# First columns formed after one row-block sum, transposed probabilities evacuated ahead of the exponentials, head squares on ScalarE

## The chip, the core and the metric

The kernel runs on one core of one Trainium2 chip. The metric is the device time of one execution in microseconds (us). The engines are TensorE (PE), VectorE (DVE), ScalarE (ACT), GpSimd (POOL) and SyncE (SP, which only issues transfers); they run side by side and meet through semaphores. Matrix products land in PSUM, in eight banks of 128 x 512 fp32.

## What is computed

One encoder layer on 512 tokens of width 1024, all in fp32. Cut to what matters here:

```python
mod = silu(c) @ w_ada + b_ada               # 6 rows of 1024: sh_a, sc_a, g_a, ...
h = layer_norm(x) * (1 + sc_a) + sh_a
na_q, na_k, na_v, d_q, d_k, d_v = split(h @ w_in)
# A) 8 heads of neighbourhood attention     -> o_na   (512 columns)
# B) 4 heads of differential attention: w = softmax(q1 k1) - lam * softmax(q2 k2); o = w @ v
o = o * rsqrt(mean(o * o, axis=-1) + 1e-5) * subln_g      # per head of 128 columns
o_diff = o * (1 - lambda_init)
x = layer_norm(alpha * x + (1 + g_a) * (concat(o_na, o_diff) @ w_out))
h = layer_norm(x) * (1 + sc_f) + sh_f
# PEER: 8 heads, top 16 of 128^2 experts each; rows of expert_down and expert_up gathered
x = layer_norm(alpha * x + (1 + g_f) * peer(h))
```

## The kernel before, in words

Every engine has one hand-written stream of instructions, and the semaphores keep them in step. There is no scheduler: the order in the code is the order on the engine. Four stages follow each other.

**The start.** The first four chunks of `w_ada` arrive as 16 transfers of 128 rows (`ada_rows`), eight for half 0 and eight for half 1. VectorE weighs them with silu(c) and adds them up, one row block at a time (`sum_rows(i, k)`, lines 1269 to 1281). When half `i` is summed, PE turns it into columns by small products with ones (`mod_columns(i)`, line 678), VectorE adds the bias and one (`mod_half(i)`, lines 1299 to 1305), and only then can ScalarE and VectorE form the modulated, transposed input `h_t` (line 1036 on ScalarE) that the products of the first input projection read (`first_proj`, line 692). In the loop of lines 1312 to 1319 `mod_half(0)` stands behind the third row block of half 1 (`n == KB + 2`). PE then computes eight partial products with blocks 0 to 3 of `h_t`, waits for the sums of half 1, and does `mod_columns(1)`.

**The projections.** PE multiplies `h_t` with six chunks of `w_in`; meanwhile VectorE sums the other chunks of `w_ada` (`sum_chunk`). The chunks go through five slots, and SP loads the next one when a slot is used up.

**The attention.** There are 32 units `a` (4 row tiles of 128 tokens by 8 units). Within a tile they alternate: a pair of neighbourhood heads ("near", two score maps of 256 columns) and one differential head (two maps of 512 columns). The groups of unit `a` are written in the order scores(a), probs_t(a-2), values(a-3). On PE that is: scores (line 762), transposes of the probabilities (`probs_t`, line 855), products with the values (line 665). VectorE adds the bias to each score map and takes the row minimum (line 1372), then does `finish_maps(a-1)` (lines 1498 to 1503: reciprocals of the sums, for differential heads the difference of the two maps, which the transposes wait for), then whatever is put between (layer norm steps of tile 0 in units 14 to 16, the choice of experts for two heads in units 21 to 31), then the scaled copy of values(a-3) into `mixed` (lines 1382 and 1387). ScalarE does the two exponentials of unit a (line 1010), **then** copies the transposed probabilities of unit a-2 out of PSUM (line 1070), which the values of a-2 wait for.

After the last unit of a tile (`LAST_UNIT`) VectorE squares the four differential heads (line 1394), sums (1395) and scales (1396); GpSimd adds the epsilon and takes the power -1/2 (lines 614 and 615); one unit later `scale_heads` (lines 1186 and 1189) applies it with four instructions and multiplies by `subln` with a fifth. PE's `mix_columns` (line 733) waits for it. Between the units PE has other work of tile 0: the output projection `out` (line 743) after units 12 and 13, `u_first` (725) and queries (717) after units 18 and 19, the key scores (751) after unit 20.

**The experts.** For each of 32 heads by 16 choices a row of `expert_down` and one of `expert_up` per token is gathered by GpSimd (line 655, 1024 gathers of 512 KB) into 8, later up to 20 places. VectorE does the dot products (line 1465), ScalarE the gelu (956) and diagonal matrices (1093), PE the weighted sums (904). Gathers 0 to 3 are issued before the attention ends; gather 4 waits until the values of the last unit are copied.

## Time and profile before

| | us |
|---|---|
| median of 3 runs | 1842.57 |
| lowest and highest | 1835.37, 1843.53 |
| the profiled execution, its own time | 1842.09 |
| its span in the trace | 1840.3 |

Busy time in the span: PE 1483.0 us, DVE 1120.7, ACT 430.7, POOL 989.8. In a timeline row the first number is the start of the work in us from the beginning of the span and the second its length; "x4" means four instructions merged, and the bracket at the end is the idle time of that engine before it and what ended it. A busy PE is not PE at its best: the column PEclk of the table of stretches gives the granted clock as a share of 2.4 GHz.

### The profile page before, as it was taken

To read this page: it belongs to the slowest core of one execution; us is meant where nothing else is said; L and a number is where in the kernel's file an instruction comes from. 1 tells how busy PE (TensorE), PEld (TensorE's weight loads), DVE (VectorE), ACT (ScalarE), POOL (GpSimd) and SP (SyncE) were. 2 spreads that over 40 slices of the span, in tenths; PEclk is the share of its full clock that TensorE was granted. 3 is DMA by queue.
4 is the path that set the end of the run, shared out by engine and by line. 5 is a ranking of instruction groups with operands and counts; after the bars stand their busy time and mean duration, and the time that the engine had idled before them with its cause. 6 is when DMAs were issued, how large, how long until landed. Compare 5 with 4: busy or idle time off the path is not lost.

```text
span 1840.3 us, 14465 instructions
## 1 busy us (share of the span) xinstructions
PE 1483.0 (81%) x4096; PEld 698.5 (38%) x4096; DVE 1120.7 (61%) x2748; ACT 430.7 (23%) x1083; POOL 989.8 (54%) x1053
## 2 busy tenths in 40 slices
PE   7999988798798888766887987877797877777775
PEld 5444456544443444222333434433343322222222
DVE  5541267877565566667666665746653756666843
ACT  3111334413222222212222222212120311112211
POOL 1000000466666566667666666666666666766663
PEclk8999998999999999999999998989888899998999
DMA  9956301699899999999999999999999899999996
GB/s 310 373 201 144 139 21 24 252 366 359 333 368 378 384 370 357 363 365 394 366 361 404 401 367 371 378 363 385 372 357 382 320 378 369 369 372 367 362 383 246
DMA packets 190885, 606.01 MB, mean 329 GB/s; under 512 B 30911, under 2 KB 31319, under 8 KB 190647
## 3 DMA queue, kind: packets, MB, share of 16 engines
q0 software_dynamic: 147456, 536.94, 76.6%
q1 hardware_dynamic: 42295, 65.34, 10.6%
q10 hardware_dynamic: 1056, 2.82, 0.5%
q8 instruction: 34, 0.56, 0.1%
q14 instruction: 44, 0.36, 0.1%
HBM read 601.68 MB, written 3.34 MB: 329 GB/s over the span
## 4 chain that ended last, share of the span: by engine, by line
PE 26%; DVE 18%; POOL 16%; issue 15%; DMA 12%; another core or an unknown queue 9%; ACT 3%; SPq 1%; DVEq 0%; POOLq 0%; ACTq 0%
POOL big L655 11%; PE pair L904 11%; PE pair L665 9%; DVE big L1465 6%; DMA big<-in_expert_up,expert_idx 6%; POOL region_v L655 5%; DMA big<-in_expert_down,expert_idx 3%; DVE region_v L1465 2%; PE pair L743 2%; DMA region_v<-in_expert_up,expert_idx 2%; PE pair L692 2%; PE pair L717 2%; DMA region_v<-in_expert_down,expert_idx 1%; SPq L506 1%
## 5 line engine op out<-in xcount | busy, mean ns | idle before, releaser
L904 PE MATMUL pair<-big 128*128 128x512 f32 x1460 | 736.5, 634 | 215.1 <-issue 87.9
L1465 DVE CUSTOM_DVE_ANT_0 big<-big,pair 128x1024 f32<-128x1024 f32 x363 | 438.7, 1219 | 186.4 <-DMA big<-in_expert_down,expert_idx 125.8
L904 PEld LDWEIGHTS pair<-big 128*128 128x128 f32 x1460 | 273.4, 199 | 591.9 <-issue 526.0
L655 POOL DMA_INDIRECT big<-in_expert_up,expert_idx x365 | 346.9, 950 | 231.0 <-issue 94.7
L655 POOL DMA_INDIRECT big<-in_expert_down,expert_idx x363 | 346.4, 954 | 139.2 <-issue 103.0
L904 PE MATMUL pair<-region_v,big 128*128 128x512 f32 x588 | 295.5, 626 | 72.7 <-DMA region_v<-in_expert_up,expert_idx 34.3
L1093 ACT ACTIVATE big<-ident,big 128x128 f32<-128x128 f32 x512 | 167.1, 391 | 306.5 <-issue 137.7
L1465 DVE CUSTOM_DVE_ANT_0 region_v<-region_v,pair 128x1024 f32<-128x1024 f32 x149 | 181.4, 1219 | 81.7 <-DMA region_v<-in_expert_down,expert_idx 62.9
L904 PEld LDWEIGHTS pair<-region_v,big 128*128 128x128 f32 x588 | 108.2, 197 | 219.3 <-issue 200.7
L655 POOL DMA_INDIRECT region_v<-in_expert_up,expert_idx x147 | 140.5, 956 | 87.2 <-issue 38.4
L655 POOL DMA_INDIRECT region_v<-in_expert_down,expert_idx x149 | 141.9, 952 | 57.4 <-issue 41.5
L614 POOL TENSOR_SCALAR small<-small 128x4 f32<-128x4 f32 (+1 forms) x6 | 1.4, 237 | 299.5 <-DVE small L1396 268.5
L665 PE MATMUL pair<-big 128*128 128x512 f32 (+1 forms) x368 | 151.0, 566 | 0.0
L717 PE MATMUL pair<-big 128*128 128x256 f32 (+1 forms) x640 | 144.3, 344 | 5.7 <-issue 3.8
L717 PEld LDWEIGHTS pair<-big 128*128 128x128 f32 x640 | 106.0, 194 | 97.7 <-issue 94.9
L956 ACT ACTIVATE big<-big 128x4 f32<-128x4 f32 x128 | 26.1, 204 | 476.1 <-issue 241.4
L1422 DVE SCALAR_TENSOR_TENSOR big<-big 128x4 f32<-128x4 f32 x128 | 28.5, 223 | 150.1 <-issue 71.6
L992 ACT ACTIVATE big<-pair 128x512 f32<-128x512 f32 (+2 forms) x74 | 33.4, 457 | 369.1 <-remote 269.4
L665 PEld LDWEIGHTS pair<-big 128*128 128x128 f32 x368 | 69.1, 192 | 79.9 <-issue 79.6
L743 PE MATMUL pair<-big 128*128 128x512 f32 x128 | 62.0, 594 | 5.2 <-issue 3.8
L1070 ACT ACTIVATE big<-pair 128x512 f32<-128x512 f32 (+2 forms) x54 | 35.3, 655 | 107.4 <-PE pair L665 99.7
L1010 ACT ACTIVATE big<-big,small 128x256 f32<-128x256 f32 (+1 forms) x64 | 38.8, 606 | 58.9 <-DVE small L1372 58.8
(150 smaller groups left out, 1072.3 us busy)
## 6 DMA issues: line engine op xcount, KB each, us to landing
big<-in_w_ada SPq DMA_DIRECT2D x8, 2048.0 KB, 21.8
big<-in_w_in SPq DMA_DIRECT2D x5, 2048.0 KB, 13.6
big<-in_w_query SPq DMA_DIRECT2D x5, 2048.0 KB
big<-in_w_ada SPq DMA_DIRECT2D x16, 512.0 KB, 12.7
big<-in_expert_up,expert_idx POOLq DMA_INDIRECT x365
big<-in_expert_down,expert_idx POOLq DMA_INDIRECT x363
big<-in_w_out SPq DMA_DIRECT2D x2, 2048.0 KB
big<-na_scr SPq DMA_DIRECT2D x24, 128.0 KB, 4.4
```

The lines of the kernel that those rows point to most:

```text
L655: nc.gpsimd.indirect_dma_start(places[place], None, (expert_down if kind == "down" else expert_up)[0], bass.IndirectOffsetOnAxis(expert_id ...
L665: last = nc.tensor.matmul(ps, a, b, start=(i == 0), stop=(i == len(pairs) - 1))
L692: last = nc.tensor.matmul(bank[b], h_t[:, k, b * P:(b + 1) * P], w_slot[ADA_FIRST][:, k, :], start=(k == 0), stop=(k == KB - 1))
L717: return nc.tensor.matmul(ps[:, 0:n * P], w_slot[query_slot(c, first)][:, k, b * P:(b + 1) * P], src, start=(k == 0), stop=(k == KB - 1))
L743: return nc.tensor.matmul(ps[:, :], src, w_slot[OUT_SLOT[s]][:, k, :], start=(k == 0), stop=(k == KB - 1))
L904: last = nc.tensor.matmul(pair[t % 2][:, s * HALF:(s + 1) * HALF], diag[:, j, :], places[place][:, s * HALF:(s + 1) * HALF], start=(h == 0 ...
L992: nc.scalar.activation(dst, ps, ACT.Copy).then_inc(act_evac, 1)
L1010: nc.scalar.activation(exps, raw, ACT.Exp, bias=row_min[:, slot:slot + 1], scale=-1.0, accum_out=row_sum[:, slot:slot + 1]).then_inc(exp_d ...
L1070: nc.scalar.activation(dst, ps, ACT.Copy, scale=scale).then_inc(act_evac, 1)
L1093: nc.scalar.activation(diag[:, j, :], ident[:, :], ACT.Copy, scale=weights[:, head % 2, j:j + 1]).then_inc(diag_done, 1)
L1422: v.scalar_tensor_tensor(out=weights[:, k, lo:lo + QUARTER], in0=gate_exps[:, k, lo:lo + QUARTER], scalar=gate_sum[:, k:k + 1], in1=acts[: ...
L1465: v.tensor_tensor_reduce(out=places[place], in0=places[place], in1=u_cur[:, :], scale=1.0, scalar=0.0, op0=ALU.mult, op1=ALU.add, accum_ou ...
```

## The change

It has four parts. At the start, `mod_half(0)` moves ahead of the second row block of half 1. In the attention, ScalarE copies the transposed probabilities of unit a-2 before the exponentials of unit a. The squares of the differential heads move from VectorE to ScalarE, one instruction per head that also sums its row. And `scale_heads` needs four instructions instead of five, since the factor 1 - lambda_init is multiplied into `subln` once, at the start. The epsilon and the 1/128 go to GpSimd's instruction. The first dot products now wait for the copy of the last values by a semaphore of their own.

```diff
-            for n, which in enumerate([heads, rows, rows, heads, heads]):
-                rsqrt(*which, n)
+            def head_norms(t):
+                pool.wait_ge(squares_ready, t + 1)
+                if t > 0:
+                    pool.wait_ge(mixed_ready, t)
+                link(nc.gpsimd.tensor_scalar(var4, head_squares[:, t % 2, :], 1.0 / P, LN_EPS, ALU.mult, ALU.add))
+                nc.gpsimd.tensor_tensor(rstd4, var4, neg_half, ALU.pow).then_inc(rstd_ready, 1)
...
+            def head_square(a):
+                t, u = ATT[a]
+                i = u - NA_PAIRS
+                act.wait_ge(dve_evac, EVAC[INDEX[("values", (a,))]][1])
...
+                last = nc.scalar.activation(square_out[:, i, :], mixed[:, t, u * P:(u + 1) * P], ACT.Square,
+                                            accum_out=head_squares[:, t % 2, i:i + 1])
+                if i == DIFF_HEADS - 1:
+                    last.then_inc(squares_ready, 1)
...
+            def probs_evacuated(a):
+                g = INDEX[("probs_t", (a,))]
+                act.wait_ge(pe_group, g + 1)
+                nc.scalar.activation(probs_t[:, a % 2, :, :].rearrange("p k s -> p (k s)"), bank_of(g), ACT.Copy)\
+                  .then_inc(act_evac, 1)
...
                 if kind == "scores":
                     a, m = args
+                    if m == 0 and a >= 2:
+                        probs_evacuated(a - 2)
...
+                if kind == "values":
+                    a, = args
+                    if a % len(UNITS) == len(UNITS) - 1:
+                        head_square(a)
+                    elif is_near(a) and a % len(UNITS) > 0:
+                        head_square(a - 1)
...
                 for i in range(DIFF_HEADS):
-                    last = v.tensor_scalar(o4[:, i, :], o4[:, i, :], rstd4[:, i:i + 1], 1.0 - LAMBDA_INIT,
-                                           ALU.mult, ALU.mult)
-                link(last)
-                v.tensor_tensor(o4, o4, subln[:, :].unsqueeze(1).to_broadcast([P, DIFF_HEADS, P]),
-                                ALU.mult).then_inc(mixed_ready, 1)
+                    last = v.scalar_tensor_tensor(out=o4[:, i, :], in0=o4[:, i, :], scalar=rstd4[:, i:i + 1], in1=subln[:, :],
+                                                  op0=ALU.mult, op1=ALU.mult)
+                last.then_inc(mixed_ready, 1)
...
             for n in range(2 * KB):
+                if n == KB + 1:
+                    mod_half(0)
                 sum_rows(n // KB, n % KB)
-                if n == KB + 2:
-                    mod_half(0)
...
-                    if u == LAST_UNIT:
-                        dve.wait_ge(dve_evac, EVAC[g][1])
-                        o = mixed[:, t, HALF:D]
-                        sq = ln_tmp[:, 0, 0:HALF]
-                        link(v.tensor_tensor(sq, o, o, ALU.mult))
-                        link(v.tensor_reduce(var4, sq.rearrange("p (h e) -> p h e", h=DIFF_HEADS), AX_X, ALU.add))
-                        v.tensor_scalar_mul(var4, var4, 1.0 / P).then_inc(var_ready, 1)
```

**VectorE in the start**, from the first row block of half 1 on, before and then after (`big`, `small` and `region_v` are SBUF arrays that hold many tiles, `pair` is PSUM; TENSOR_TENSOR and SCALAR_TENSOR_TENSOR on `mod_cols` are `mod_half(0)`; `ada_in8` to `ada_in11` are the arrivals of the row blocks):

```order
L1274 TENSOR_SCALAR big<-big,small 128x1024 [waits ada_in8]
L1318 COPY t_rep<-big 32x64 [waits t5_in,dve_step]
L1276 SCALAR_TENSOR_TENSOR big<-big,small 128x1024 [waits ada_in9]
L1276 SCALAR_TENSOR_TENSOR big<-big,small 128x1024 [waits ada_in10,dve_step]
L1303 TENSOR_TENSOR mod_cols<-pair,cols 128x4 [waits mod_summed,dve_step]
L1304 SCALAR_TENSOR_TENSOR mod_cols<-pair,cols 128x4
L1276 SCALAR_TENSOR_TENSOR big<-big,small 128x1024 [waits ada_in11]
```

```order
L1312 TENSOR_SCALAR big<-big,small 128x1024 [waits ada_in8]
L1356 COPY t_rep<-big 32x64 [waits t5_in,dve_step]
L1341 TENSOR_TENSOR mod_cols<-pair,cols 128x4 [waits mod_summed]
L1342 SCALAR_TENSOR_TENSOR mod_cols<-pair,cols 128x4
L1314 SCALAR_TENSOR_TENSOR big<-big,small 128x1024 [waits ada_in9]
L1314 SCALAR_TENSOR_TENSOR big<-big,small 128x1024 [waits ada_in10,dve_step]
L1314 SCALAR_TENSOR_TENSOR big<-big,small 128x1024 [waits ada_in11,dve_step]
```

The two instructions of `mod_half(0)` have moved past two row blocks and the arrival of the third.

**ScalarE in the attention**, units 8 to 11 (128x256 are the exponentials of a near unit, 128x512 from `big` those of a differential one, 128x512 from `pair` the copy of transposed probabilities, 128x128 a square), before and then after:

```order
L1010 ACTIVATE big,small<-big,small 128x512 [waits dve_evac] x2
L1070 ACTIVATE big<-pair 128x512 [waits pe_group]
L1010 ACTIVATE big,small<-big,small 128x256 [waits dve_evac] x2
L1070 ACTIVATE big<-pair 128x512 [waits pe_group]
L1010 ACTIVATE big,small<-big,small 128x512 [waits dve_evac] x2
L1070 ACTIVATE big<-pair 128x512 [waits pe_group]
```

```order
L1022 ACTIVATE big<-pair 128x512 [waits pe_group]
L1043 ACTIVATE big,small<-big,small 128x512 [waits dve_evac] x2
L1013 ACTIVATE big,x_sums<-big 128x128 [waits dve_evac]
L1022 ACTIVATE big<-pair 128x512 [waits pe_group]
L1043 ACTIVATE big,small<-big,small 128x256 [waits dve_evac] x2
L1013 ACTIVATE big,x_sums<-big 128x128 [waits dve_evac]
```

The copy stands in front of the exponentials, and a square stands behind some of them.

**VectorE at the end of a tile**, from the last values of tile 0 to the scaled heads, before and then after:

```order
L1387 TENSOR_SCALAR big<-pair,small 128x128 [waits pe_group]
L1394 TENSOR_TENSOR big<-big 128x512 [waits dve_evac]
L1395 TENSOR_REDUCE small<-big 128x4 [waits dve_step]
L1396 TENSOR_SCALAR small<-small 128x4 [waits dve_step]
L1372 ISA big,small<-pair,big 128x512 [waits pe_group]
...
L1186 TENSOR_SCALAR big<-big,small 128x128 [waits rstd_ready]
L1186 TENSOR_SCALAR big<-big,small 128x128 x3
L1189 TENSOR_TENSOR big<-big,subln 128x512 [waits dve_step]
```

```order
L1426 TENSOR_SCALAR big<-pair,small 128x128 [waits pe_group]
L1411 ISA big,small<-pair,big 128x512 [waits pe_group]
...
L1226 SCALAR_TENSOR_TENSOR big<-big,small,subln 128x128 [waits rstd_ready]
L1226 SCALAR_TENSOR_TENSOR big<-big,small,subln 128x128 x3
```

Three instructions are gone behind the last values, and one in the scaling.

## Rows read from the trace of the kernel before

**Rows 1.** Stretches: start:end, length, busy us of each engine, PEclk, DMA share, GB/s.

```profile
70.40:214.60 144.20, 144.20 (x337) 63.58 (x336) 39.76 (x56) 18.47 (x25) 0.00 (x0) 1.00 0.60 190
...
277.20:286.30 9.10, 8.68 (x40) 7.68 (x40) 7.53 (x19) 4.06 (x11) 0.00 (x0) 0.50 0.63 99
301.20:344.00 42.80, 28.95 (x189) 20.45 (x190) 40.82 (x156) 20.34 (x56) 5.21 (x6) 0.96 0.18 61
...
460.00:1840.00 1380.00, 1077.18 (x2566) 470.74 (x2564) 863.13 (x2114) 297.86 (x778) 895.95 (x942) 0.94 0.96 366
```

**Rows 2.** Timeline of the start: start, length, engine, line, operation, idle before.

```profile
28.33 1.59 PE L678 MATMUL pair<-big 128*128 128x1 f32 x13
...
29.69 0.18 DVE L1318 COPY t_rep<-big 32x64 f32<-32x64 f32 x1
...
32.85 1.28 DVE L1276 SCALAR_TENSOR_TENSOR big<-big,small 128x1024 f32<-128x1024 f32 x1 [1.32 <-DMA big<-in_w_ada]
...
34.17 0.16 DVE L1303 TENSOR_TENSOR mod_cols<-pair,cols 128x4 f32<-128x4 f32 x1
...
34.32 6.60 DVE L1276 SCALAR_TENSOR_TENSOR big<-big,small 128x1024 f32<-128x1024 f32 x5
34.50 2.78 ACT L1036 ACTIVATE big<-pair,mod_cols 128x512 f32<-128x512 f32 x4 [9.48 <-DVE mod_cols L1304]
...
35.43 10.01 PE L692 MATMUL pair<-big 128*128 128x512 f32 x16 [5.51 <-ACT big L1036]
...
40.95 1.01 SPq L498 DMA_DIRECT2D big<-in_w_ada  x2
...
45.27 1.84 PE L678 MATMUL pair<-big 128*128 128x1 f32 x16
```

**Rows 3.** Transfers issued: the first chunk of `w_in`, KB each, median us to landing.

```profile
big<-in_w_in SPq DMA_DIRECT2D x2, 1024.0 KB, 12.8
```

**Rows 4.** Timeline inside one pair of attention units (tile 1).

```profile
231.44 0.72 ACT L1010 ACTIVATE big<-big,small 128x512 f32<-128x512 f32 x1 [1.63 <-DVE small L1372]
...
232.86 0.57 ACT L1070 ACTIVATE big<-pair 128x512 f32<-128x512 f32 x1
...
233.58 1.13 PE L665 MATMUL pair<-region_v,big 128*128 128x128 f32 x8 [0.20 <-ACT big L1070]
...
234.09 0.75 DVE L1503 SCALAR_TENSOR_TENSOR big<-big,small 128x512 f32<-128x512 f32 x1
...
235.70 0.55 PE L855 MATMUL pair<-ident,big 128*128 128x128 f32 x3
```

**Rows 5.** Timeline: PE's waits after tile 0 and tile 1, and GpSimd's gather 4.

```profile
244.63 1.13 PE L665 MATMUL pair<-region_v,big 128*128 128x128 f32 x8 [1.05 <-ACT big L1070]
...
247.99 7.10 PE L743 MATMUL pair<-big 128*128 128x512 f32 x16 [1.36 <-ACT big L992]
...
282.56 2.05 PE L665 MATMUL pair<-region_v,big 128*128 128x128 f32 x8 [0.42 <-ACT big L1070]
...
347.25 1.15 POOL L655 DMA_INDIRECT region_v<-in_expert_down,expert_idx  x1 [2.65 <-PE pair L733]
```

**Rows 6.** Table of waits of PE, 214 to 350 us: total, times, longest.

```profile
PE pair L665 <- ACT big L1070: 14.0, 11, 2.9
```

**Rows 7.** Timeline of VectorE at the end of tile 2: squares, scaling, and what follows each.

```profile
324.39 0.69 DVE L1394 TENSOR_TENSOR big<-big 128x512 f32<-128x512 f32 x1
...
325.92 0.68 DVE L1372 CUSTOM_DVE_ANT_0 big<-pair,big 128x512 f32<-128x512 f32 x1
...
328.46 0.88 DVE L1186 TENSOR_SCALAR big<-big,small 128x128 f32<-128x128 f32 x4
...
329.99 0.42 DVE L1372 CUSTOM_DVE_ANT_1 big<-pair,big 128x256 f32<-128x256 f32 x1
```

**Rows 8.** Groups of ScalarE instructions: busy us, mean ns of one, idle before them.

```profile
L1010 ACT ACTIVATION_READ_ACCUMULATOR big<-big,small 128x1 f32 x64 | 11.9, 187 | 0.0
L1093 ACT ACTIVATE big<-ident,big 128x128 f32<-128x128 f32 x512 | 167.1, 391 | 306.5 <-issue 137.7
```

36 lines of the change are left out of this document (24 added, 12 removed).

## The prediction, on record before the changed kernel ran

> **What bounds the kernel now.** I read the table of stretches first. From 460 us to the end the transfers hold a share of 0.96 while no engine is full (PE 1077 of 1380 us) [rows 1]: the gathers set the pace, and the stage ends as much earlier as its stream starts earlier. The change touches only work before it, so the question is how much earlier the gathers begin. Before that, from 70.4 to 214.6 us, PE is busy for 144.20 of 144.20 us [rows 1]: what is won ahead of the projections reaches their end if the weights arrive. In the attention, two regimes alternate. From 301.2 to 344.0 VectorE works 40.82 of 42.80 us [rows 1]; the rest is the short steps between linked instructions, and ScalarE and PE have room. Earlier, in tiles 0 and 1, PE is nearly full and waits at single places for ScalarE's copy; the timeline shows these places. Only what shortens the engine that rules a stretch counts there.
>
> **Part one, the first columns.** PE ends the column products of half 0 at 29.92 (28.33 + 1.59), and VectorE's small copy ends at 29.87 (29.69 + 0.18), yet `mod_half(0)` starts at 34.17, behind the row block that had waited 1.32 us for its transfer [rows 2]. It moves to about 29.95, so ScalarE's first h_t moves from 34.50 to 30.3 and PE's products from 35.43 to 31.2: 34.17 - 29.95 = 4.2 us. What is next late? The products need the first half of the weights; two such transfers took 12.8 us in the median [rows 3], and the second one's queue was already empty at about 40.9, so the first, issued 14 us earlier, was in by then. After eight products (16 records, 10.01 us [rows 2]) PE needs the sums of half 1. These end at 40.92 (34.32 + 6.60), and SP, which waits for them too, issued at 40.95 [rows 2]. The change puts `mod_half(0)` (0.2 us) into a place where VectorE waits 1.32 us for a transfer anyway, so the sums end as before or 0.2 us earlier. Products that start at 31.2 and take the same 10.0 us end at 41.2, just behind the sums; `mod_columns(1)` moves from 45.27 to 41.0 to 41.2. If the clock rose sooner, the sums would stop the gain at 45.27 - 41.0 = 4.3; were the products to lose a little more at half speed, it would be 3.8. I take 4.2. The projections' chunks are issued as slots come free, which moves with PE.
>
> **Part two, the copy ahead of the exponentials.** In a pair of units of tile 1 the exponentials run from 231.44, the copy follows at 232.86 and ends at 233.43, and PE starts the values at 233.58, 0.20 us late [rows 4]. With the copy first, it stands right behind the transposes of its unit, a whole unit before its values are due, and this gap goes. There are three like it up to 240 us: 0.6 us. More would not come, because PE is full between them. At the end of tile 0 the squares delay the score maps, hence the exponentials, hence the copy, and PE waits 1.05 us at 244.63 [rows 5]; both causes go. Behind it ScalarE copies the transposed mix after the exponentials and the 0.57 us copy, which is now out of the way: of the 1.36 us wait at 247.99 [rows 5] I take off 0.5. So the output projection of tile 0 starts 0.6 + 1.05 + 0.5 = 2.15 us sooner, besides part one. From there to 277 us nothing more is won: first PE is full with that projection, then VectorE with the layer norm of tile 0. The 0.42 us wait at 282.56 [rows 5] goes by the same mechanism: 2.6 us in all.
>
> From 301 us on the reordering wins nothing, although PE waits for that copy again and again there: VectorE has no gap [rows 1], so PE only waits at another place. This is where the table of waits misleads: it puts 14.0 us of PE's waiting down to the copy [rows 6], and I count 2.6.
>
> **Part three, squares and scaling.** At the end of each tile VectorE loses the time from 324.39 to 325.92, 1.53 us [rows 7]. The scaling took 1.53 us too (328.46 to 329.99), 0.88 of it the four small instructions [rows 7]. The trace has no three-operand instruction on 128 columns. Its cost is at least that of the four small ones (0.88 us), and at most four times a third of the 0.75 us of one with 512 columns [rows 4] plus overhead, about 1.4 us; nearer to the first, since at 128 columns most is fixed: 1.1 us, saving 0.4 (0.1 to 0.65). The `subln` multiplication happens once, 0.3 us, in a stretch in which VectorE waits. Where does this count? Tile 0 is in part two. Tile 1's is followed by the queries on PE and hidden. Tile 2's lies in the full stretch: 1.53 + 0.4 = 1.9 us. Tile 3's squares come behind the last values, after gather 4 [rows 5] has been released; they hasten only the first dot products, for which the data come at the transfers' pace: nothing.
>
> The trace shows a scalar-times-tensor instruction at 0.22 us per 128 columns in a run of four [rows 7]. The Trainium skill (VectorE: DVE Perf Modes, The perf-mode tier table) says that fp32 work with one tensor operand runs at twice the rate of work with two. The fused form gives that up. By its two rates the four fused instructions would take 0.3 us more than the four small ones, an estimate from that page, and the saving would be 0.35 us instead of the 0.4 above; no run here shows it yet.
>
> On ScalarE a square of 128 columns costs some 0.39 us, as the diagonals do, and 0.19 for reading the accumulator [rows 8]: 0.6 us, 16 times. Behind a waiting square stand the next copy and exponentials. The squares of units 1, 3 and 5 of a tile wait for nothing. That of unit 7 waits for VectorE's copy of the values; the next score maps take VectorE longer (0.7 us each) than the square, so it costs no one. GpSimd's norm then starts when VectorE copies the values plus 0.6 us and is ready, 1.5 us later, before VectorE has done two maps and asks for it. Behind the last square of tile 3 ScalarE's copies of the mix for tile 1 wait 0.5 us longer. PE then reaches its first expert sums 0.5 us later at most, while these wait for a dot product whose data arrive by transfer: nothing to 0.5.
>
> The Trainium skill (the same page, The TRN2 errata) says that ScalarE pays a fixed latency for each instruction that reads SBUF and advises tiles of 512 or more: four small squares instead of one large one. ScalarE is busy for 20.34 of 42.80 us in the full stretch [rows 1], so here the price falls beside the path; by that rule it would count only in the fourth rival.
>
> **Sum.** 4.2 + 2.6 + 1.9 = 8.7 us earlier at gather 4 (347.25 [rows 5] becomes 338.5). The profiled execution took 1842.09 us, of which 1840.3 is the span and 1.8 lies around it; that is 0.5 below the median of the runs shown. 1842.1 - 8.7 = 1833.4 us, 0.50% under the median.
>
> **Rivals.**
> First, half of it gets lost. The wins are a few small waits, and each can be replaced by the wait behind it: the sums of half 1, a weight chunk that lands late in the projections, the diff of maps that PE's transposes need, the first expert stretch, where PE and transfers are both nearly full. For it speaks that three of the terms are under 1.1 us and were cut by hand; against it, that 4.2 + 1.9 rest on an engine without gaps. If only these two pass but 2 us of them are lost in the first gathers: 1842.1 - 4.1 = 1838.
>
> Second, the clock. From 277.2 to 286.3 PE works 8.68 us at half clock [rows 1] after VectorE's layer norm has let it idle. With the new order the idle time before is one longer gap instead of two, and everything comes 6.3 us sooner, so this stretch can shrink, move or grow. At full clock its work would take 4.3 us less, of which VectorE would take back about 1.3: 3 us, to 1830.4; a second such stretch in a full part costs the same, 1836.4. The Trainium skill (TensorE: Matmul & The Clock Gate, Part 1) says that the number of slow matmuls varies from run to run of the same kernel; that gives this rival a chance both ways.
>
> Third, nothing arrives at the end: the gather stage takes up the shift, as its own variation (8 us between the runs shown) is as large as the sum. Its time stays within 1839 to 1843. Against it: a share of 0.96 over 1380 us [rows 1] leaves nothing that could expand by itself.
>
> Fourth, slower: ScalarE becomes the link that rules. The copy now waits for PE's transposes, which end about 0.7 us behind the scores (three of the four take 0.55 [rows 4]), and the exponentials wait behind it: they would start some 0.55 us later than 231.44 [rows 4] and end at 233.5. The difference of maps (line 1503) starts at 234.09 and ends at 234.84; PE asks for it at 235.70 [rows 4], after the change 0.2 earlier. So 0.6 to 0.7 us more per unit are free. If the square and an unseen latency made it 1.7 us, every pair would be 1 us longer: 16 - 6.1 = 10 us slower, 1852. It decides from 0.96 us per pair. I see no row that gives it.
>
> **How the numbers follow.** All terms as worked out, 1831 to 1835.5: 0.60, nearly half of it on either side of the 0.5% bound. Half lost, 1838: 0.17. Clock, 0.06 each way. Nothing arrives: 0.07. Slower by ScalarE: 0.04. Half a per cent, 9.2 us, is about what a measurement of this kernel can tell from no change. Faster by more than that (under 1833.4): 0.60 x 0.62 for the main case and the scatter towards the fastest runs, 0.37, + 0.06 = 0.43, and 0.02 from the cases at the edge: 0.45. Slower: 0.04, with the scatter 0.05. The rest, 0.50, is the same. Range: the case of half lost and both clock cases are in, the bounds of the terms (4.3 + 3.2 + 2.2 = 9.7 and 3.8 + 2.0 + 1.6 = 7.4) too, with some us for the scatter of medians: 1828 to 1840.5.
>
> **What would show it.** Part one: `mod_half(0)` at 29.9 to 30.2, PE's products at 31.2, `mod_columns(1)` at 41.0 to 41.3, the attention 4.2 us sooner. Part two: no PE wait for the copy in tile 1; the output projection at 241.6. Part three: two maps directly behind the last values of each tile, four fused instructions in 1.1 us, no wait for GpSimd; gather 4 at 338.5. The forecast is wrong if PE waits for a weight chunk in the projections, if the exponentials wait for the copy while VectorE waits for them, or if the stretch from gather 4 to the end is not 1493 us as before.

## The result, and the profile after

On the chip of the first comparison the changed kernel took 1826.51 us (median of 7 runs, 1824.30 to 1834.49), the kernel before 1837.85 us (median of 7, 1835.37 to 1843.53): ratio 0.9941, 95% interval 0.9926 to 0.9956, or 10.8 us less. The time lies 6.9 us below the forecast and 1.5 us below its range. Two later comparisons on other chips gave 0.9944 (0.9922 to 0.9965) and 0.9964 (0.9953 to 0.9975). Weighed by their intervals the three give 0.9954, or 8.4 us.

The profiled execution took 1830.48 us, 1828.7 of it the span. Like the profiled execution of the kernel before, it lies some 4 us above the median of its kernel. At five points of the two traces (start of the work named, in us from the start of the span):

| point | before | after | sooner | since the point above | forecast |
|---|---|---|---|---|---|
| first scores of the attention | 215.42 | 213.71 | 1.71 | 1.71 | 4.2 |
| output projection of tile 0 | 247.99 | 243.00 | 4.99 | 3.28 | 2.15 |
| first query product after tile 1 | 287.10 | 281.02 | 6.08 | 1.09 | 0.42 |
| gather 4 | 347.25 | 339.06 | 8.19 | 2.11 | 1.9 |
| end of the span | 1840.3 | 1828.7 | 11.6 | 3.4 | 0 |

**The start** (against [rows 2]; timeline of the changed kernel: start, length, engine, line, operation, idle before):

```profile
29.34 0.75 DVE L1312 TENSOR_SCALAR big<-big,small 128x1024 f32<-128x1024 f32 x1 [2.71 <-DMA big<-in_w_ada]
...
30.23 0.14 DVE L1341 TENSOR_TENSOR mod_cols<-pair,cols 128x4 f32<-128x4 f32 x1
...
30.68 5.42 DVE L1314 SCALAR_TENSOR_TENSOR big<-big,small 128x1024 f32<-128x1024 f32 x4 [0.24 <-DMA big<-in_w_ada]
31.47 10.07 PE L702 MATMUL pair<-big 128*128 128x512 f32 x16 [1.84 <-ACT big L1079]
...
37.64 4.00 DVE L1314 SCALAR_TENSOR_TENSOR big<-big,small 128x1024 f32<-128x1024 f32 x3 [1.54 <-DMA big<-in_w_ada]
...
41.78 1.92 PE L688 MATMUL pair<-big 128*128 128x1 f32 x16 [0.25 <-DVE big L1314]
43.56 8.81 PE L702 MATMUL pair<-big 128*128 128x512 f32 x16
```

The order did what was said: `mod_half(0)` at 30.23, products at 31.47, 4.0 us sooner. `mod_columns(1)` comes only 3.5 us sooner: the sums end at 41.64 (37.64 + 4.00), and PE, done with its products at 41.54, waits for them. And then, at 44.3, the granted clock falls behind the one-column products, from one level (2.4 GHz) to the other (1.2 GHz), so that the next 16 products take 8.81 us. The table of stretches of the changed kernel, one us each (start:end, length, busy us of each engine, PEclk, DMA share, GB/s):

```profile
44.00:45.00 1.00, 1.00 (x3) 0.45 (x2) 0.99 (x2) 0.78 (x1) 0.00 (x0) 0.63 1.02 371
45.00:46.00 1.00, 1.00 (x2) 0.41 (x2) 0.82 (x5) 0.00 (x0) 0.00 (x0) 0.50 1.06 391
46.00:47.00 1.00, 1.00 (x2) 0.34 (x1) 0.00 (x0) 0.00 (x0) 0.00 (x0) 0.50 1.01 373
47.00:48.00 1.00, 1.00 (x3) 0.42 (x2) 0.00 (x0) 0.00 (x0) 0.00 (x0) 0.66 1.06 414
```

PE is busy in every one of them: the loss shows in no table of waits, only in the column of the clock. In the kernel before, the same table has 1.00 from 42 us on; its first line:

```profile
44.00:45.00 1.00, 1.00 (x4) 0.52 (x3) 0.00 (x0) 0.00 (x0) 0.00 (x0) 1.00 1.01 366
```

**Pairs of tile 1** (against [rows 4]). A pair is one near and one differential unit. Transposes (L855, now L865) and values (L665, now L675), first of the kernel before, then of the changed one:

```profile
230.60 0.66 PE L855 MATMUL pair<-ident,big 128*128 128x128 f32 x4
...
232.72 0.66 PE L855 MATMUL pair<-ident,big 128*128 128x128 f32 x4
...
235.70 0.66 PE L855 MATMUL pair<-ident,big 128*128 128x128 f32 x4
```

```profile
228.20 0.66 PE L865 MATMUL pair<-ident,big 128*128 128x128 f32 x4
...
228.89 0.60 ACT L1022 ACTIVATE big<-pair 128x512 f32<-128x512 f32 x1 [0.84 <-PE pair L865]
...
229.39 0.71 ACT L1043 ACTIVATE big<-big,small 128x512 f32<-128x512 f32 x1
...
230.32 0.66 PE L865 MATMUL pair<-ident,big 128*128 128x128 f32 x4
...
230.80 0.30 ACT L1013 ACTIVATE big<-big 128x128 f32<-128x128 f32 x1
230.81 1.06 PE L675 MATMUL pair<-region_v,big 128*128 128x128 f32 x8
231.00 0.19 ACT L1013 ACTIVATION_READ_ACCUMULATOR big<-big 128x1 f32 x1
...
232.86 0.66 PE L865 MATMUL pair<-ident,big 128*128 128x128 f32 x4
```

A pair lasts 4.66 us (232.86 - 228.20) instead of 5.10 (235.70 - 230.60). The copy (L1022) now stands ahead of the exponentials (L1043), which start 1.19 us behind the transposes instead of 0.84, and nobody waits for that. The square (L1013) runs beside the values.

**Ends of tiles** (against [rows 5] and [rows 7]), timeline of the changed kernel:

```profile
239.33 1.13 DVE L1226 SCALAR_TENSOR_TENSOR big<-big,small,subln 128x128 f32<-128x128 f32 x4
...
240.13 1.06 PE L675 MATMUL pair<-region_v,big 128*128 128x128 f32 x8
...
243.00 7.11 PE L753 MATMUL pair<-big 128*128 128x512 f32 x16 [0.94 <-ACT big L1002]
...
272.15 1.09 PE L865 MATMUL pair<-ident,big 128*128 128x128 f32 x4 [4.41 <-DVE big L1535]
...
276.94 1.92 PE L675 MATMUL pair<-region_v,big 128*128 128x128 f32 x8
...
281.02 3.81 PE L727 MATMUL pair<-big 128*128 128x128 f32 x32 [0.78 <-ACT big L1002]
...
320.75 1.13 DVE L1226 SCALAR_TENSOR_TENSOR big<-big,small,subln 128x128 f32<-128x128 f32 x4
321.80 0.42 DVE L1411 CUSTOM_DVE_ANT_1 big<-pair,big 128x256 f32<-128x256 f32 x1
...
339.06 0.94 POOL L665 DMA_INDIRECT region_v<-in_expert_down,expert_idx  x1 [2.64 <-PE pair L743]
```

The 1.05 us wait of PE at the values is gone, and so is the 0.42 us wait, now at 276.94; of the wait ahead of the output projection 0.94 is left. The scaling holds VectorE for 1.05 us (320.75 to 321.80).

**Waits of PE** (against [rows 6]): line waiting, line waited for, total, times, longest. First two more lines of the kernel before, 214 to 350 us, then the changed kernel, 206 to 342 us.

```profile
PE pair L855 <- ACT big L1070: 5.1, 4, 2.6
PE pair L855 <- DVE big L1503: 2.2, 3, 1.1
```

```profile
PE pair L865 <- DVE big L1535: 15.7, 8, 4.4
```

No wait is put down to the copy any more, and those for the difference of maps (L1503, now L1535) have grown from 2.2 to 15.7 us. All waits of PE together fell from 26.2 to 20.0 us. So most of the 14.0 us moved elsewhere, as the prediction said of the stretch in which VectorE is full.

**Stretches** (against [rows 1]) of the changed kernel: behind tile 0's layer norm, the full stretch of VectorE, and the gathers.

```profile
268.90:278.30 9.40, 6.15 (x31) 5.95 (x32) 9.11 (x27) 4.57 (x15) 0.80 (x2) 0.53 0.19 36
295.00:336.20 41.20, 31.30 (x194) 23.74 (x193) 38.93 (x152) 22.66 (x68) 5.52 (x6) 0.88 0.20 69
460.00:1828.00 1368.00, 1069.60 (x2547) 466.10 (x2546) 858.82 (x2108) 298.22 (x777) 890.60 (x937) 0.94 0.97 367
```

The gathers run at the same share and rate (0.96 and 366 GB/s before, 0.97 and 367 after). From gather 4 to the end of the span there are 1489.6 us, against 1493.0.

### The profile page after: what moved, and what is told of

Same layout as the page of the kernel before. It is cut to its first block, busy times and chain, and to the rows that moved or that the text cites. A ratio compares the mean times of both kernels' runs of the same rounds, so it can differ in the third digit from the quotient of the medians.

```text
span 1828.7 us, 14488 instructions
## 1 busy us (share of the span) xinstructions
PE 1481.6 (81%) x4096; PEld 699.0 (38%) x4096; DVE 1111.8 (61%) x2733; ACT 437.3 (24%) x1115; POOL 989.9 (54%) x1053
## 4 chain that ended last, share of the span: by engine, by line
PE 23%; DVE 22%; issue 16%; POOL 15%; DMA 12%; another core or an unknown queue 8%; ACT 2%; SPq 1%; DVEq 0%; POOLq 0%
POOL big L665 11%; PE pair L675 9%; DVE big L1497 8%; PE pair L914 7%; DMA big<-in_expert_down,expert_idx 5%; POOL region_v L665 5%; DMA big<-in_expert_up,expert_idx 4%; DVE region_v L1497 3%; DMA region_v<-in_expert_up,expert_idx 2%; PE pair L727 2%; PE pair L702 1%; PE pair L753 1%; SPq L508 1%; DMA region_v<-in_expert_down,expert_idx 1%
## 5 line engine op out<-in xcount | busy, mean ns | idle before, releaser
L665 POOL DMA_INDIRECT big<-in_expert_up,expert_idx x365 | 347.4, 952 | 235.6 <-remote 95.1
L665 POOL DMA_INDIRECT big<-in_expert_down,expert_idx x363 | 344.6, 949 | 134.2 <-issue 101.2
L665 POOL DMA_INDIRECT region_v<-in_expert_up,expert_idx x147 | 140.2, 954 | 86.9 <-issue 38.7
L665 POOL DMA_INDIRECT region_v<-in_expert_down,expert_idx x149 | 142.9, 959 | 57.2 <-issue 41.7
L675 PE MATMUL pair<-big 128*128 128x512 f32 (+1 forms) x368 | 151.0, 566 | 0.0
L1002 ACT ACTIVATE big<-pair 128x512 f32<-128x512 f32 (+2 forms) x74 | 33.5, 458 | 355.7 <-remote 263.3
L675 PEld LDWEIGHTS pair<-big 128*128 128x128 f32 x368 | 69.1, 192 | 79.9 <-issue 79.6
L1411 DVE CUSTOM_DVE_ANT_1 big<-pair,big 128x256 f32<-128x256 f32 x32 | 12.2, 420 | 60.1 <-PE pair L772 60.0
```

Source lines behind the costliest of these rows:

```text
L665: nc.gpsimd.indirect_dma_start(places[place], None, (expert_down if kind == "down" else expert_up)[0], bass.IndirectOffsetOnAxis(expert_id ...
L675: last = nc.tensor.matmul(ps, a, b, start=(i == 0), stop=(i == len(pairs) - 1))
L1002: nc.scalar.activation(dst, ps, ACT.Copy).then_inc(act_evac, 1)
```

## The experiments

Theory A: the terms before gather 4 make the gain, and the gather stage passes it on but scatters between executions. Theory B: the end gets something that the terms don't hold, or the gather stage answers to the order of the start. All ratios are to the kernel before on the same chip. The table has one row per profile. Its columns are the start of `mod_columns(1)`, the first scores, gather 4, and the time from there to the end of the span.

| kernel | columns(1) | scores | gather 4 | rest | ratio (95%) |
|---|---|---|---|---|---|
| before | 45.27 | 215.42 | 347.25 | 1493.0 | 1 |
| before, again | 43.76 | 213.91 | 345.91 | 1504.7 | 1 |
| copy alone | 43.82 | 213.97 | 344.59 | 1500.1 | 0.9991 (0.9974, 1.0007) |
| squares alone | 45.41 | 215.56 | 347.83 | 1509.8 | 0.9998 (0.9981, 1.0015) |
| copy and squares | 45.05 | 215.20 | 341.13 | 1504.0 | 0.9968 (0.9952, 0.9984) |
| start alone | 41.21 | 211.43 | 343.47 | 1506.8 | 1.0019 (1.0002, 1.0037) |
| start alone, again | 41.78 | 213.70 | 348.39 | 1503.9 | 1.0000 (0.9982, 1.0018) |
| start and squares | 41.09 | 211.31 | 339.90 | 1498.6 | 0.9986 (0.9968, 1.0004) |
| start and copy | 41.44 | 211.67 | 344.00 | 1506.7 | 0.9989 (0.9970, 1.0008) |
| after | 41.78 | 213.71 | 339.06 | 1489.6 | 0.9941 (0.9926, 0.9956) |
| after, again | 42.16 | 212.31 | 338.26 | 1502.1 | 0.9944 (0.9922, 0.9965) |
| after, third | 41.42 | 213.34 | 338.93 | 1501.2 | 0.9964 (0.9953, 0.9975) |
| late by 4 powers | 41.45 | 215.02 | 344.71 | 1499.7 | 0.9976 (0.9962, 0.9990) |
| late by 8 powers | 41.09 | 213.01 | 346.95 | 1501.0 | 0.9994 (0.9979, 1.0009) |
| 20 products first | 42.61 | 211.05 | 336.97 | 1510.2 | 0.9944 (0.9926, 0.9962) |
| 20 first, again | 43.07 | 211.50 | 337.43 | 1500.1 | |
| 24 products first | 45.84 | 212.55 | 338.47 | 1500.6 | 0.9954 (0.9935, 0.9974) |
| 24 first, again | 44.23 | 210.94 | 338.55 | 1506.5 | |

### One part at a time

The changed kernel as it is:

> The changed kernel once more. Theory A (everything is won before gather 4; the 3.4 us by which the stretch from gather 4 to the end was shorter in the first profile, 1489.6 instead of 1493.0, are scatter of the gather stage): gather 4 between 336.5 and 339.5 us, the stretch behind it anywhere from 1486 to 1494 us, here and in the kernel before on the same chip alike; median 8 to 11 us under before. Theory B (the gather stage itself has become shorter, since VectorE starts its dot products without the squares of tile 3): the stretch is again 2 to 4 us shorter than that of before, and the total is again 11 us under. On the clock at the start: if the fall behind the columns of half 1 (44.2 to 47.7 us at half speed in the first profile) is chance, a second profile may lack it, and the attention then begins at 211.5 to 212.0 instead of 213.7.

The kernel before with part one alone:

```diff
             for n in range(2 * KB):
+                if n == KB + 1:
+                    mod_half(0)
                 sum_rows(n // KB, n % KB)
-                if n == KB + 2:
-                    mod_half(0)
```

> The kernel before with the first part alone (the columns of half 0 formed behind one row block). Forecast on record: attention begins 4.2 us sooner. After the first profile: 3.5 us sooner at the columns of half 1, of which the half-speed stretch behind them gives back 1.7, so 1.7 to 4.0 us sooner at the attention, the same at gather 4, and 0.999 to 0.998 in time. Theory B adds nothing here.

The kernel before with the copy moved (the same lines as in the change):

```diff
                     a, m = args
+                    if m == 0 and a >= 2:
+                        probs_evacuated(a - 2)
...
+                if kind == "probs_t":
+                    if args[0] >= len(ATT) - 2:
+                        probs_evacuated(args[0])
+                    continue
```

> The kernel before with the second part alone (transposed probabilities evacuated ahead of the exponentials). By the forecast on record: 0.6 us in the pairs of tile 1, 0.5 to 1 us behind tile 0, 0.4 behind tile 1, none from 301 us on: 1.5 to 2 us at gather 4. By the first profile: a pair takes 4.66 us instead of 5.10, 1.6 us by the end of tile 0, about 1 more behind it, 1.1 behind tile 1: 3 to 4 us at gather 4, and again none in the stretch that VectorE fills.

The changed kernel without parts one and two, so with the squares and the scaling alone:

```diff
-                if n == KB + 1:
-                    mod_half(0)
                 sum_rows(n // KB, n % KB)
+                if n == KB + 2:
+                    mod_half(0)
...
-                    if m == 0 and a >= 2:
-                        probs_evacuated(a - 2)
...
                 if kind == "probs_t":
-                    if args[0] >= len(ATT) - 2:
-                        probs_evacuated(args[0])
+                    probs_evacuated(args[0])
                     continue
```

> The kernel before with squares on ScalarE and fused scaling alone. Forecast: 1.9 to 2.1 us in tile 2 (full VectorE), and part of PE's 1.05 us wait behind tile 0: 2.5 to 3.5 us at gather 4. Theory B (an earlier first dot product shortens the gather stage): total gain 2 to 4 us larger than the one at gather 4. Theory A: total gain equal to it within the scatter. If the square or the changed order on ScalarE cost something, the pairs of tile 1 would take more than 5.10 us.

Measured on one chip: 0.9944 for all three, but 1.0019, 0.9991 and 0.9998 for the parts. They add up to nothing, while the whole has 10 us. At gather 4 the profiles give 3.8, 2.7 and -0.6 us, together 5.9, against the first trace of the kernel before, where the whole has 9.0. So part of what is missing is missing already ahead of the gathers. In the changed kernel's second profile the stretch behind gather 4 took 1502.1 us, outside the 1486 to 1494 of theory A, and it is not the 2 to 4 us shorter that theory B wanted either: it is longer than the 1493.0 of the first trace before. The attention began at 212.31 without a fall of the clock, 0.3 us later than expected. The timeline of VectorE shows it for the copy alone at the last values of the attention:

```profile
342.04 0.29 DVE L1395 TENSOR_TENSOR big<-pair,small 128x128 f32<-128x128 f32 x1 [2.61 <-PE pair L665]
343.86 0.35 DVE L1400 TENSOR_SCALAR big<-pair,small 128x128 f32<-128x128 f32 x1 [1.52 <-PE pair L665]
```

In both traces of the kernel before, and in the first one of the changed kernel, these two waits are 1.39 and 0.78. Behind its last maps VectorE has nothing left to do, so PE's last transposes and values are on the path, with nothing beside them to hide behind (below: the bare end). In this execution they ran at half clock, as its stretches show:

```profile
336.00:340.00 4.00, 1.00 (x7) 0.84 (x7) 3.23 (x9) 1.21 (x4) 3.31 (x3) 0.87 1.06 404
340.00:344.00 4.00, 4.00 (x20) 4.00 (x20) 0.43 (x2) 0.60 (x1) 0.00 (x0) 0.50 1.02 386
```

PE was busy 1.00 of the 4.00 us in which the clock fell. It costs 1.96 us (2.61 + 1.52 - 1.39 - 0.78), and the squares alone show the same 2.61 and 1.52. All four profiles with neither of the two parts have 1.39 and 0.78.

### The other pairs, and part one again

Part one alone, the same kernel as above on another chip:

> The kernel before with part 1 alone (mod_half(0) behind one sum of half 1), once more, on another chip. On the first chip its fourth gather started 3.8 us sooner than in the kernel before, and yet its time was 1.0019 of the kernel before: behind the fourth gather it had some 8 us more than that one. Theory A (what lies ahead of the gathers adds up, and the length of the gather stage scatters between loadings of a program and chips by several us, for no reason in the change): scores begin near 211.5, the fourth gather near 343.5, and the ratio is drawn anew, near 0.998 (4 us of 1845). Theory B (the gather stage answers to this order of the start, and takes part 1's gain back each time): the ratio is 1.002 again, within 0.0015.

Copy and squares together, with its lines against the changed kernel behind it:

> The changed kernel without part 1: the copy ahead of the exponentials and the squares on ScalarE together. Alone, the copy had brought 2.8 us at the fourth gather and the squares nothing (-0.5), each with 1.5 to 1.7 us lost to TensorE at half clock on the attention's last products. Theory A (the gains of the three parts add up at the fourth gather once that loss is left out): 2.8 + 1.6 from the copy, 1.9 less half a us from the squares, less one loss of 1.6 or none: 4.2 to 5.9 us sooner than before, so gather 4 near 341.5 to 343, ratio 0.9968 to 0.9977. Theory B (parts arrive at the end only all together, through the gather stage): ratio 0.999 to 1.001 whatever the fourth gather shows.

```diff
-                if n == KB + 1:
-                    mod_half(0)
                 sum_rows(n // KB, n % KB)
+                if n == KB + 2:
+                    mod_half(0)
```

Part one and the squares, again with the lines against the changed kernel behind it:

> The changed kernel with the copy of the transposed probabilities back behind the exponentials: part 1 and the squares on ScalarE. Theory A (gains before the fourth gather add up, the rest scatters): 3.9 us from the start and between -0.5 and 1.3 from the squares, so gather 4 at 342.2 to 344 and a ratio of 0.9972 to 0.9982. Theory B (parts arrive only all together): 0.999 to 1.002.

```diff
-                    if m == 0 and a >= 2:
-                        probs_evacuated(a - 2)
...
                 if kind == "probs_t":
-                    if args[0] >= len(ATT) - 2:
-                        probs_evacuated(args[0])
+                    probs_evacuated(args[0])
                     continue
```

Part one and the copy (the lines shown above for part one alone and for the copy alone):

> The kernel before with part 1 and the copy ahead of the exponentials, the squares and the scaling left on VectorE. Theory A: 3.9 and 2.8 to 4.4 us, so gather 4 at 339 to 340.7 and a ratio of 0.9955 to 0.9964. Theory B (parts arrive only all together): 0.999 to 1.002. If the squares are what the attention's end needs (without them VectorE is late there and TensorE idles into its half clock), the last values wait 2.6 and 1.5 us as in the copy alone, instead of 1.4 and 0.8.

Copy and squares together came out as theory A had it (0.9968; gather 4 at 341.13, 0.4 us sooner than its range), and B's 0.999 to 1.001 lies outside its interval. The two pairs with part one stay short of A, at 0.9986 and 0.9989, and neither refuses B's 0.999 to 1.002. At gather 4 start and copy came 3.3 us later than A's range, start and squares 2.3 us sooner. Part one alone is no gain a second time. Its scores were late (213.70), and its attention took 2.7 us more than that of the first trace of this kernel. The query products show 1.9 of them, the first of these lines from the first trace and the second from this one:

```profile
283.11 3.81 PE L717 MATMUL pair<-big 128*128 128x128 f32 x32 [0.78 <-ACT big L992]
```

```profile
285.38 5.73 PE L717 MATMUL pair<-big 128*128 128x128 f32 x32 [0.78 <-ACT big L992]
```

The half-clock stretch behind the layer norm lasted 13.6 us here (275.8 to 289.4) and 10.2 in the first trace and in both of the kernel before, so it reached into the queries.

The attention itself, from the first scores to gather 4, is where parts two and three act. It lasts

- 131.8, 132.0, 132.0 and 134.7 us with neither of them,
- 130.6 and 132.3 with the copy,
- 132.3 and 128.6 with the squares,
- 125.9, 125.4, 126.0 and 125.6 with both, and 125.9, 125.9, 125.9 and 127.6 in the kernels with more products first (below), which have both too.

Both bring 6.3 us on the mean against the first three (125.7 against 132.0; the 134.7 is the profile with the long half-clock stretch), the forecast was 4.5. Cut at the checkpoints of the first table, the copy alone gives 1.74 us by the output projection and 1.4 more by the query product (nothing more of the latter together with part one), the squares 1.23 and 0.0 (0.4 together with part one). From the queries to gather 4, 60.2 us in the kernel before are 58.0 to 59.3 with both. The copy alone has 62.1 there in both of its profiles, which is 60.2 and the 1.96 us of the bare end: no gain of its own, as forecast for VectorE's stretch. The squares have 58.5 in the profile with full clock at the end and 61.8 in the one without. So the two terms of the attention do add up at gather 4 where the clock doesn't take them back, and the clock took back 1.96 us in three of the four profiles with one of these two parts. In the ten with both, the last two waits sum to 2.17 to 4.13 us, 3.0 on the mean, against 3.64 in those four. So the bare end explains a part of the missing gain. The rest of it isn't explained (the times of start and copy stay 4.6 us short of theory A's range, of start and squares 0.7 us). Nor is a gain of time by part one shown anywhere: the whole has 0.9954 and the whole without it 0.9968, a difference of 0.0014 (-0.0004 to 0.0032).

### Does the gather stage pass a shift on?

The changed kernel with linked powers on GpSimd, eight or four of them, right ahead of gather 4:

```diff
                     pool.wait_ge(pe_group, INDEX[("values", (last,))] + 1)
+                    for _ in range(8):
+                        link(nc.gpsimd.tensor_tensor(var4, var4, neg_half, ALU.pow))
                 elif n == PLACES:
```

> The changed kernel with eight linked powers of 128x4 on GpSimd right ahead of the fourth gather (about 1.1 us each by its own row of 1.01 us): gather 4 and all behind it start some 9 us later, nothing else is touched. Theory A (the gather stage is a stretch of fixed length behind gather 4, bound by the transfers, and only scatters): the whole 9 us arrive, so the gain of the change is gone and the ratio to the kernel before is 0.998 to 1.000. Theory B (gathers issued before the fifth place keep the transfers going, or the stage takes back what comes late): less than half of it arrives, ratio below 0.9965.

> The same with four powers: gather 4 some 4.5 us later, which is the size of what part 1 was meant to bring. Theory A: the ratio to the kernel before is 0.0024 above that of the changed kernel, near 0.9966. Theory B (a shift of this size is lost in the gather stage, as part 1's seemed to be): the ratio stays at that of the changed kernel, 0.994 to 0.995.

> The changed kernel as it is, beside the two kernels with late gathers on the same chip. Theory A: 0.994 again (0.9926 to 0.996), and a profile with gather 4 near 338 to 339.5 and a gather stage anywhere between 1489 and 1510 us. Theory B (the 10 us were partly luck of two chips): above 0.9965.

> The kernel before as it is, for a second trace of it. If the start and the gathers of its first trace are typical, mod_columns(1) starts near 45.3, scores near 215.4 and gather 4 near 347.3. If the attention's last products often fall to half clock in it too (they did in four of the seven other profiles with VectorE as the bound there), gather 4 comes 1.5 to 5 us later than in its first trace, and the parts' gains at that point were counted against too good a run.

The timeline of GpSimd with eight powers:

```profile
338.03 8.64 POOL L663 TENSOR_TENSOR small<-small 128x4 f32<-128x4 f32 x8 [2.35 <-PE pair L745]
346.95 1.02 POOL L667 DMA_INDIRECT region_v<-in_expert_down,expert_idx  x1 [0.28 <-POOL small L663]
```

Gather 4 is 8.9 us late by it, and the time rose from 0.9964 to 0.9994: 0.0030, with both intervals 0.0011 to 0.0049, or 2 to 9 us of the 8.9. With four powers it is 4.6 us late, and the time rose by 0.0012 (-0.0006 to 0.0030). Four don't tell the theories apart. For eight, A's 0.998 to 1.000 came and B's "below 0.9965" did not. But that bound was reckoned from 0.9942; from this chip's 0.9964 B's "less than half" means below 0.9988, and the interval (0.9979 to 1.0009) has room for that. That a late start of the gathers does arrive at the end is shown; how much of it, between a quarter and all with the middle at two thirds, stays open. The changed kernel's own 0.9964 on this chip lies between what A expected (up to 0.996) and what B did (above 0.9965).

The second trace of the kernel before has gather 4 at 345.91, so the first was no lucky one; its start was 1.5 us sooner, and its attention took the same 132.0. The rest of the span scatters from 1490 to 1510 us. The two shortest, 1493.0 and 1489.6, are the two traces of the first comparison, in which the kernel before was also the quickest (1837.85 us, and 1849.42 to 1853.76 in the others). But one kernel on one chip also gave 1510.2 and 1500.1 (20 products first), so 10 us of it is scatter between executions. The gather stage's answer to the order of the start, which B asked for, isn't seen: the thirteen profiles with part one took 1502.1 us on the mean, the five without it 1502.3.

### The clock at the start

Nine profiles with part one had their scores at 212.8 on the mean, five without it at 214.8: 2.0 us, not 4.2. At `mod_columns(1)` the means are 41.5 and 44.7, 3.2 us apart. In five of the nine the clock fell 0.9 to 2.5 us behind the start of `mod_columns(1)`, and these had their scores at 213.8, the other four at 211.7. In eight of the nine PE had first waited for the sums (0.1 to 1.4 us); the five without part one never wait there and never fell. These two kernels take the wait away by putting four or eight more wide products in front, with PE's work unchanged in sum:

The one with 20 products first:

```diff
                     for b in range(2):
                         first_proj(b, range(EARLY))
+                    first_proj(2, range(EARLY // 2))
                     mod_columns(1)
-                    for b in range(2, TILES):
-                        first_proj(b, range(EARLY))
+                    first_proj(2, range(EARLY // 2, EARLY))
+                    first_proj(3, range(EARLY))
```

> The same with 20 products ahead and 12 behind. Theory W: mod_columns(1) near 43.0, no wait and no fall, scores at 211.3 to 212.0. Theory C: the clock falls in about half of the profiles. Time: 0.993 to 0.996 by either; against the changed kernel as it is no more than 1 us (0.0005) can be won on the mean by W, below what the times tell.

> A second profile of the kernel with 20 products ahead. W: again no wait, no fall between 42 and 49, scores at 211.3 to 212.0. C: a fall in one of two.

The one with 24 products first:

```diff
-                    for b in range(2):
+                    for b in range(3):
                         first_proj(b, range(EARLY))
                     mod_columns(1)
-                    for b in range(2, TILES):
+                    for b in range(3, TILES):
```

> The changed kernel with 24 instead of 16 of half 0's wide products ahead of mod_columns(1), so 8 instead of 16 behind it; TensorE's work is the same. Theory W (TensorE's wait for the last sums, then the thin products, lets its clock fall): mod_columns(1) starts near 44.8 without a wait, the clock stays full from 40 to 50, and the first scores come at 211.3 to 212.3. If half 1's columns come late by it (8 products of 0.44 us are all that covers them), TensorE waits 0.5 to 1.5 us near 50 and scores come at 212.5. Theory C (chance): the clock falls here as often as before, in about half of the profiles, with scores near 213.6 then. Time: 0.993 to 0.996 by either.

> A second profile of the kernel with 24 products ahead. W: again no wait, no fall between 42 and 49, scores at 211.3 to 212.5. C: a fall in one of two.

Timeline of PE with 20 products first (second profile), and its stretches:

```profile
31.56 11.67 PE L702 MATMUL pair<-big 128*128 128x512 f32 x20 [1.94 <-ACT big L1080]
43.07 1.84 PE L688 MATMUL pair<-big 128*128 128x1 f32 x16
44.77 5.40 PE L702 MATMUL pair<-big 128*128 128x512 f32 x12
```

```profile
44.00:45.00 1.00, 1.00 (x10) 1.00 (x10) 0.05 (x1) 0.00 (x0) 0.00 (x0) 1.00 0.83 272
45.00:46.00 1.00, 1.00 (x3) 0.43 (x3) 0.96 (x4) 0.72 (x1) 0.00 (x0) 1.00 0.97 365
46.00:47.00 1.00, 1.00 (x3) 0.38 (x2) 1.00 (x6) 0.05 (x1) 0.00 (x0) 1.00 1.04 394
```

There is no wait and no fall in all four profiles, and the scores come at 211.5 on the mean, 3.3 us sooner than without part one (three of the four lie 0.3 to 0.4 us outside the ranges of theory W, two of them sooner). With the nine and the five above: the clock fell in five of eight profiles in which PE had waited there, and in none of ten in which it had not. The same thin products stand in all of them, so they alone don't do it. Nor is the wait alone enough, and its length doesn't sort the cases: the clock fell behind waits of 0.1, 0.25, 0.42, 0.56 and 1.41 us and not behind 0.1, 1.18 and 1.30. Theory W fits, but chance isn't ruled out by these kernels: with the five falls in nine from above, four profiles without one would come by chance in 4 of 100 cases. And whether the missing wait or the additional wide products did it isn't told apart, since both were changed together. In the time (0.9944 and 0.9954) these kernels can't be told from the changed one; at gather 4 the one with 20 is at 337.2 on the mean, the changed kernel at 338.8, 1.6 us later. By that point it is the better version.

## Why the prediction was right or wrong

**The sum.** 8.7 us were forecast at gather 4, the first pair of traces has 8.2, the means of two and three traces 7.8 (346.6 and 338.8). The three comparisons together have 8.4 us of time, and 8.7 of 1842.1 is a ratio of 0.9953, inside the first interval too. The mechanism, that the gain is what the gathers start sooner, fits this and the late gathers, which passed on between a quarter and all of their delay. That the sum came out at gather 4 is luck in part: part one brought 2.5 us less than forecast in the first pair, part two 1.8 us more.

**Where 1833.4 went wrong.** The step that failed is the one that made the sum against the profiled execution's 1842.09 and held the gather stage at 1493 us. Of the 6.9 us to the measured 1826.51, 4.2 lie in the kernel before itself, whose median beside it was 1837.85; 8.7 off that is 1829.2. The other 2.6 lie within the interval of the ratio (8.1 to 13.6 us gained). In the two profiled executions 3.4 us lie behind gather 4, in a stretch that differed by 10 us between two executions of one kernel on one chip. The text had named this scatter (8 us between the runs shown), but as a reason for the third rival, and gave the range only some us for it. The lower bound of 1828.0 didn't even hold the lowest run shown less the gain: 1835.37 - 8.7 = 1826.7. That a share of 0.96 "leaves nothing that could expand by itself" was a wrong reading too: the kernel before took 1504.7 us there in its second trace.

**Part one, 4.2.** Mis-sized: 1.7 us in the first trace, 2.0 on the mean, and its time alone is 1.0019 and 1.0000. Three things were taken for fixed. The start to compare with moves by itself: `mod_columns(1)` at 45.05 to 45.41 in three of the five profiles without part one, and at 43.8 in two, one of them the second trace of the same kernel. The sums ended at 41.64, not at 40.9, as PE's products were done and a row block had kept VectorE waiting 1.54 us, so they became the bound ("the sums would stop the gain") at 3.5. And the clock fell behind the thin products, which is in no term: 16 products took 8.81 us, and 7.11 in the first profile of part one alone, where it didn't fall. The second rival had the clock, at another place and at no place of this kind. Without a fall the scores came 3.1 us sooner on the mean (211.7 against 214.8).

**Part two, 2.6.** Right in its mechanism, too small: 4.4 us, of them 1.6 up to the transposes ahead of tile 0's last values instead of 0.6, and 1.7 from there to the output projection instead of 1.55. The step that failed here took PE's idle of 0.20 us [rows 4] for all that a late copy costs. Its end is modelled; from the transposes' start to the values' start it was 0.86 us (233.58 - 232.72), and with the copy in time 0.49 (230.81 - 230.32): 0.37 us, nearly twice the idle figure. The wait at 282.56 went as said, but that stretch got 1.1 us shorter instead of 0.42. Some 0.6 of it is the wait, counted from start to start (282.56 - 277.15 against 276.94 - 272.15); the rest is work that ran at full clock again, as the half clock ended at 279.8 in the changed kernel, ahead of the queries at 281.02, and at 287.0 in the kernel before, just ahead of its queries at 287.10. That nothing is won from 301 us on agrees with both profiles of the copy without the squares, and in the table of waits most of the 14.0 us moved to the difference of maps.

**Part three, 1.9.** Right in the first pair: 2.1 us from the query product to gather 4. In the four profiles of the attention with both parts this stretch is 1.4 us shorter on the mean (58.8 against 60.2), as the bare end ran at half clock in some. The four fused instructions took 1.13 us as estimated (1.1), and the scaling 1.05 instead of 1.53: 0.48 saved for 0.4. A square took 0.30 and 0.19 us, less than the 0.39 and 0.19 taken from the diagonals, and VectorE didn't wait for GpSimd's norm. On the rule of the Trainium skill (VectorE: DVE Perf Modes, The perf-mode tier table), that fp32 work with one tensor operand runs at twice the rate of work with two: the fused four took 0.25 us more than the small four (1.13 against 0.88 [rows 7]), and the page's estimate was 0.3, so this trace agrees within 0.05 us.

**Rivals.** Half lost: part one did lose half and more, in part as this rival had it (by the sums of half 1), but part two gave most of it back. Clock: the stretch behind the layer norm kept its 10.2 us in the first pair of traces, but began in PE's idle time, 2.6 us ahead of its work (269.5 against 272.15) instead of 0.35 us (276.8 against 277.15), so less work fell into it; in six of the ten profiles with both parts it lasted only 6.8 us. Against that stands the new fall behind `mod_columns(1)`. Nothing arrives: refused by the ratio of the whole and by the eight powers. Slower by ScalarE: the exponentials did start 0.35 us later behind the transposes (0.55 forecast), and in the pairs of tile 1 nobody waited for them.

## What to carry to other kernels

Count a late operand from the start of the producer to the start of the consumer in both orders, and not by the idle figure, which hangs on modelled ends. When a thin, waiting step of TensorE is brought forward, look at the granted clock behind it as well as at the waits, and try more wide work ahead of it, so that the wait is covered: here it cost no time that could be told, and the clock fell in none of four profiles. Where a long transfer-bound stage scatters by more than the change is worth, forecast the ratio, set the absolute range by the spread of that stage, and judge parts at the last checkpoint ahead of it, with more than one profile each.

## What the hardware showed that I had not expected

TensorE's granted clock fell to half while the engine was busy without a gap: at 44.3 us in the changed kernel, 2.5 us behind the start of 16 one-column products (1.92 us) that had followed a wait of 0.25 us, and for 3.4 us. The same products without a wait ahead of them cost no clock in ten of ten profiles. The Trainium skill (TensorE: Matmul & The Clock Gate, Part 1) says that the number of slow matmuls at a kernel's start varies from run to run of the same kernel. This fall in mid-kernel varied too: it came in two of three profiles of the changed kernel and in one of two of part one alone.

At the attention's end the same last two waits of VectorE were 2.17 us together at full clock and 4.13 at half; in the three profiles of the changed kernel they were 2.17, 3.41 and 2.77. And the stage of gathers, at a DMA share of 0.96 before and 0.97 after, took from 1490 to 1510 us in 18 profiles on several chips, and 1500.1 and 1510.2 us for one kernel on one chip: that spread alone is more than the whole change is worth.
